# A decoder block on eight cores: attention steps at fixed joints between products, PSUM banks taken by the order in which they are left, and two x buffers

### What is the reference?

```python
h = modulate(rmsnorm(x, norm1_w[l]), shift1, scale1)        # shift, scale, gate: silu(c) @ w_ada + b_ada
q, k, v, g, lr, cb, cc, cx, ga, gb = jnp.split(h @ w_in[l], SPLIT_IDX, axis=-1)
log_a = jax.nn.log_sigmoid((lr @ w_gate_up[l] + b_gate[l]).astype(jnp.float32)) / GATE_TAU
o = gla_chunked(qh, kh, vh, lah)                            # 4 heads, d_k 128, d_v 256, causal, decaying state
o = rmsnorm(o, gla_norm_w[l]).reshape(B, S, GLA_DV).astype(x.dtype)
y_a = (o * jax.nn.silu(g)) @ w_proj_a[l]
u = cc * cx
y_b = (cb * causal_depthwise_conv(u, conv_w[l])) @ w_proj_b[l]
z = jax.nn.sigmoid(ga) * y_a + jax.nn.sigmoid(gb) * y_b
x = x + gate1[:, None, :] * (z @ w_out[l])
h2 = modulate(rmsnorm(x, norm2_w[l]), shift2, scale2)
x = x + gate2[:, None, :] * (jnp.square(jax.nn.relu(h2 @ w_mlp1[l])) @ w_mlp2[l])
return rmsnorm(x, final_norm_w)                             # BATCH 4, SEQ 4096, D 1024, D_FF 4096
```

### What does the change do?

The list of steps is written anew. Attention steps stand at fixed places between the products of the next tile (`among`) instead of being woven by cost: scores and state update before product j, output two or three products later, normalization one further, transpose later still. Gates stand three products behind `lr`; transposes of the next tile stand among products, not in one row, and so do the MLP's. In the first half the float32 part of q and k of the first block becomes steps of its own (`qf`, `kf`) which fill the front. In the second half x has two buffers, tiles are loaded and normalized one tile further ahead, the key weights are loaded behind the adaLN weights and the second tile of x, and the first key products (`k0`) come after the adaLN products. A bank is taken by whose last reader comes first in the list of steps, not in turn. Some evictions change between ACT and DVE.

```diff
-    def __init__(self):
-        self.n, self.free, self.held, self.at = 0, [()] * 8, set(), {}
+    def __init__(self, place):
+        self.place, self.free, self.held, self.at = place, [()] * 8, set(), {}
     def take(self, w, key, *frees, hold=False):
-        while self.n % 8 in self.held:
-            self.n += 1
-        b = self.n % 8
-        self.n += 1
+        left = [max([self.place[f] for f in self.free[b]], default=-1) for b in range(8)]
+        b = min((b for b in range(8) if b not in self.held), key=lambda b: left[b])
         for name, value in self.free[b]:
             w.wait_ge(name, value)
         self.free[b], self.at[key] = frees, b
...
         self.NW = 4 if first else 5
+        self.NX = 1 if first else 2
         self.plan = weight_plan()
...
             return "a" if (i[0] in (0, 3, 6) if self.first else i[0] // 2 % 2 == 0) else "d"
         if kind == "hT0":
-            return "a" if i[0] in (2, 6) else "d"
+            return "d"
         if kind == "cast":
-            return "d" if i[0] == "q" or i[1] % 3 else "a"
+            return "d" if i[1] % 3 else "a"
         if kind == "xtr":
-            return "a" if i[1] % 4 == 3 or (i[0] < self.NP and i[1] % 2) else "d"
+            return "a" if i[1] % 3 != 1 or (i[0] < self.NP and i[1] % 2) else "d"
         if kind == "ktp":
...
     def gate_steps(self, u):
-        out = [(0.25, ("gate", u, h)) for h in range(4)]
-        if u >= self.NP:
-            out.append((0.0, ("dec", u)))
-        return out
+        return [("gate", u, h) for h in range(4)]
...
         out += [("lr0",)]
         if self.first:
             out += [("cast", "k", kc) for kc in range(8)]
-        out += [("k0", h) for h in range(4)]
-        out += [("ada", 0), ("load", 6), ("ada", 1), ("load", 7), ("shb",)] if self.first else [
-            ("ada", 0), ("ada", 1), ("xload", 1), ("shb",)]
         if self.first:
-            out += [("xload", 1)] + [("h32", kc) for kc in range(8)]
-        out += [("lr", 0)] + [st for _, st in self.gate_steps(0)]
-        if self.first:
-            out += [("hT0", kc) for kc in range(8)]
+            out += [("k0", h) for h in range(4)]
+            out += [("ada", 0), ("load", 6), ("ada", 1), ("load", 7), ("shl",), ("xload", 1)] + [("h32", kc) for kc in range(8)]
+            out += [("lr", 0), ("kf", 0), ("kf", 1), ("shb",)]
+            for hd in range(4):
+                out += [("gate", 0, hd), ("cast", "q", 2 * hd), ("cast", "q", 2 * hd + 1)]
+            out += [("kf", 2), ("kf", 3)] + [("hT0", kc) for kc in range(8)]
         else:
-            out += [("hTh",), ("e2", 0)]
-            for s in range(self.seq[1].n):
-                out += [("sq", 1, s)]
-            for s in range(self.seq[1].n):
-                out += [("xs", 1, s)]
-            out += [("xload", 2)]
+            sq, xs = self.norm(1)
+            tr = [("xtr", 1, kc) for kc in range(8)]
+            out += [("ada", 0), ("ada", 1), ("shl",), ("xload", 2), ("lr", 0)] + self.gate_steps(0) + [("hTh",)] + sq + [("e2", 0)] + xs
+            out += [("xload", 3), ("shb",), ("k0", 0), ("kp", 0, 0)] + tr[0:4] + [("k0", 1), ("kp", 0, 1), ("ktp", 0, 0)] + tr[4:8]
+            out += [("k0", 2), ("kp", 0, 2), ("ktp", 0, 1), ("lr", 1), ("k0", 3), ("kp", 0, 3), ("ktp", 0, 2)] + self.gate_steps(1)
         return out
+    def norm(self, u):
+        n = self.seq[u].n
+        return [("sq", u, s) for s in range(n)], [("xs", u, s) for s in range(n)]
     def past_steps(self, i):
+        gs = self.gate_steps(i + 1)
+        sq, xs = self.norm(i + 3) if i < 3 else self.norm(6) if i == 4 else ([], [])
+        tr = [("xtr", i + 2, kc) for kc in range(8)] if i < 4 else []
         if i:
+            out = [("lr", i + 1), ("kp", i, 0), ("kp", i, 1), ("ktp", i, 0)] + gs[0:2] + [("kp", i, 2), ("ktp", i, 1)] + gs[2:4]
+            out += [("kp", i, 3), ("ktp", i, 2)] + sq
         else:
+            sq2, xs2 = self.norm(2)
+            out = sq2 + xs2 + [("xload", 4)]
+        if i + 1 < self.NP:
+            out.append(("e2", i + 1))
+        out += [("m", i, 0, 0), ("ktp", i, 3)] + tr[0:2] + [("m", i, 0, 1)] + tr[2:4] + [("m", i, 1, 0)] + tr[4:6] + [("m", i, 1, 1)] + tr[6:8]
         if i == 0:
+            out += sq
+        out += xs + [("m", i, 2, 0), ("m", i, 2, 1), ("m", i, 3, 0), ("m", i, 3, 1)]
+        if i + 5 <= 7:
+            out.append(("xload", i + 5))
         if i < 2:
+            out.append(("load", 5 + i, i + 2))
         elif i == 2:
...
+    def among(self, products, t, per, late=()):
+        put = {1: list(late)}
+        for s in range(self.main[t].n):
+            j = round(s * per)
+            o = j + (3 if s == 0 and per > 4 else 2)
+            up = [("U", t, s)] if self.main[t].s0 + s < self.NS - 1 else []
+            for k, steps in ((j, [("A", t, s)] + up), (o, [("O", t, s)]), (o + 1, [("N", t, s)]), (max(o + 2, j + round(per) + 1), [("T", t, s)])):
+                put.setdefault(k, []).extend(steps)
+        out = []
+        for i, steps in enumerate(products):
+            out += put.pop(i, []) + steps
+        return out, [st for i in sorted(put) for st in put[i]]
     def dense_steps(self, t):
         T = self.main[t]
         u = self.NP + t
         nx = u + 1 if t + 1 < self.NT else None
         nn = u + 2 if t + 2 < self.NT else None
+        tr = [("xtr", nx, kc) for kc in range(8)] if nx else []
+        sqs = [("sq", nn, s) for s in range(self.seq[nn].n)] if nn else []
+        xss = [("xs", nn, s) for s in range(self.seq[nn].n)] if nn else []
+        out = [[(k, t, h)] for h in range(4) for k in ("q", "k")]
+        out += [[("v", t, n, s)] for n in range(2) for s in range(T.n)]
+        for h in range(4):
+            out[2 * h + 3].append(("ktr", t, h))
+        out[2].append(("dec", u))
         if nx is None:
+            j = self.plan.index(("c", 0)) + (0 if self.first else 1)
+            out[7] += [("load", j), ("load", j + 1)]
+            return out
+        if nn and (self.first or nn > 7):
+            out[0].append(("xload", nn))
+        for kc in range(8):
+            out[kc].append(tr[kc])
         gs = self.gate_steps(nx)
+        out.insert(9, [("lr", nx)])
+        for i, st in enumerate(sqs):
+            out[8 + i].append(st)
+        out[12] += xss[0:2] + gs[0:2]
+        out[13] += xss[2:] + gs[2:]
+        return out
...
+    def first_dense(self):
+        T, nx, nn = self.main[0], self.NP + 1, self.NP + 2
+        vs = [[("v", 0, n, s)] for n in range(2) for s in range(T.n)]
+        sq = lambda a: [("sq", a, s) for s in range(self.seq[a].n)]
+        xs = lambda a: [("xs", a, s) for s in range(self.seq[a].n)]
+        tr = [("xtr", nx, kc) for kc in range(8)]
+        gs = self.gate_steps(nx)
+        out = [[("qf", h)] for h in range(4)] + [[("k", 0, h)] for h in range(4)]
+        out += [[("q", 0, h), ("ktr", 0, h)] for h in range(4)]
+        out[8].append(("dec", self.NP))
+        out[5] += sq(nx)[0:2]
+        out[7] += sq(nx)[2:]
+        out[9] += xs(nx)[0:2]
+        out[10] += xs(nx)[2:] + [("xload", nn)]
+        for i in range(4):
+            vs[1 + i] += tr[2 * i:2 * i + 2]
+        vs.insert(5, [("lr", nx)])
+        vs[4] += sq(nn)[0:2]
+        vs[5] += sq(nn)[2:]
+        vs[6] += xs(nn)
+        vs[7] += gs[0:2]
+        vs[8] += gs[2:]
+        return out + vs
...
         for i in range(self.NP):
             out += self.past_steps(i)
-        d0 = self.dense_steps(0)
+        flat = lambda groups: [st for g in groups for st in g]
         if self.first:
-            out += [st for _, st in d0]
+            out += flat(self.first_dense())
         else:
-            out += [("ks",)] + [st for _, st in d0[0:12]]
-            out += weave(d0[12:], self.s0_steps())
+            d0 = self.dense_steps(0)
+            out += [("ks",)] + flat(d0[0:8]) + weave([(1.8, st) for st in flat(d0[8:])], self.s0_steps())
+        late = []
         for t in range(1, NT):
-            out += weave(self.gla_steps(t - 1), self.dense_steps(t))
+            d = self.dense_steps(t)
+            got, late = self.among(d, t - 1, len(d) / self.main[t - 1].n, late)
+            out += got
         jc = self.plan.index(("c", 0))
         nxt = [jc + 2 if self.first else jc + 3]
...
-            for t in range(NT):
-                cps.append((5.2, ("cv", m, t)))
-            cps += [(0.01, st) for st in more()]
-            if m == 0:
-                cps.append((0.01, ("cbm",)))
-            cps.append((1.9, ("ada", 4 + m)))
-            cps += [(0.01, st) for st in more()]
-            if m == 5:
-                cps.append((0.01, ("a2",)))
-        n = next(i for i, (_, st) in enumerate(cps) if st[0] == "cv" and st[1] == 2)
-        out += weave(self.gla_steps(NT - 1), cps[0:n]) + [st for _, st in cps[n:]]
+            cps += [[("cv", m, t)] for t in range(NT)]
+            cps[-1] += more() + [("ada", 4 + m)] + more() + ([("a2",)] if m == 5 else [])
```

(179 more changed lines are left out.)

40 lines of the change are left out of this document (7 added, 33 removed).

### What did one profiled run look like?

The page is one execution under the profiler, slowest core; times in us unless marked ns, Lnnn a source line. Parts: engine busy times, 40 slices in busy tenths (PEclk is TensorE's granted clock), DMA queues, the critical chain, the costliest instruction groups (busy, mean ns, idle before and its releaser), DMA issues.

```text
span 1356.0 us, 20654 instructions; the slowest of 8 cores (1335.9 to 1356.0 us)
## 1 busy us (share of the span) xinstructions
PE 1249.9 (92%) x7099; PEld 664.1 (49%) x7099; DVE 732.2 (54%) x1238; ACT 417.0 (31%) x958; POOL 93.8 (7%) x135
## 2 busy tenths in 40 slices
PE   3688787897999999999999999979999999999996
PEld 2454454444555555555555544534444544544453
DVE  4535655555656654333323366646656666564776
ACT  4326545432222133211111144531121211213443
POOL 3002232231000000000000000000000000000000
PEclk9889998899999999999999999979999999999998
DMA  9911000063253441112211550030330033033122
GB/s 220 221 47 48 24 24 1 1 140 55 55 95 69 84 96 32 31 32 50 45 31 32 171 156 1 1 78 1 63 62 1 1 63 63 1 63 63 63 93 111
DMA packets 16172, 84.44 MB, mean 62 GB/s; under 512 B 2128, under 2 KB 2224, under 8 KB 10432
## 3 DMA queue, kind: packets, MB, share of 16 engines
q0 software_dynamic: 8208, 56.66, 21.1%
q1 hardware_dynamic: 7712, 26.13, 5.3%
q10 hardware_dynamic: 144, 0.26, 0.1%
HBM read 124.40 MB, written 8.91 MB: 98 GB/s over the span
## 4 chain that ended last, share of the span: by engine, by line
PE 85%; DMA 4%; DVE 4%; ACT 3%; issue 3%; POOL 0%; DVEq 0%; POOLq 0%; ACTq 0%
PE psf L704 81%; DMA wsl_a<-w 2%; DMA w32k_a<-w_k 2%; PE psf L997 1%; DMA wsl_a<-w_conv 0%; ACT xnb_a L1123 0%; ACT on_a L1330 0%; PE psf L1000 0%; DVE Bt_a L1601 0%; PE psf L823 0%; ACT Bt_a L1223 0%; DVE xnb_a L1496 0%; PE psf L1009 0%; PE psf L829 0%; PE psf L1060 0%
## 5 line engine op out<-in xcount | busy, mean ns | idle before, releaser
L704 PE MATMUL psf<-hT_a,wsl_a 128*128 128x384 bf16 (+1 forms) x3488 | 668.8, 348 | 16.2 <-ACT on_a L1330 5.8
L704 PEld LDWEIGHTS psf<-hT_a,wsl_a 128*128 128x128 bf16 x3488 | 340.9, 98 | 315.5 <-issue 26.0
L704 PE MATMUL psf<-wsl_a,aT_a 128*128 128x512 bf16 (+1 forms) x1096 | 242.7, 382 | 6.3 <-DMA wsl_a<-w 4.7
L1402 ACT ACTIVATE t_a<-psf 128x384 f32<-128x384 f32 (+1 forms) x160 | 84.3, 532 | 317.2 <-PE psf L704 292.9
L704 PEld LDWEIGHTS psf<-wsl_a,aT_a 128*128 128x128 bf16 x1096 | 107.9, 99 | 136.4 <-issue 12.8
L1842 DVE TENSOR_TENSOR aT_a<-t_a 128x384 bf16<-128x384 f32 (+1 forms) x144 | 88.0, 613 | 125.6 <-ACT t_a L1402 125.6
L1809 DVE TENSOR_TENSOR t_a<-t_a,psf 128x384 f32<-128x384 f32 (+1 forms) x80 | 48.6, 608 | 158.6 <-ACT t_a L1374 158.6
L1850 DVE TENSOR_TENSOR t_a<-psf,g2b_a 128x512 f32<-128x512 f32 x134 | 92.5, 691 | 48.5 <-PE psf L704 48.5
L1374 ACT ACTIVATE t_a<-psf 128x384 f32<-128x384 f32 (+1 forms) x80 | 42.6, 533 | 188.5 <-PE psf L704 188.4
L1852 DVE TENSOR_TENSOR x_a<-x_a,t_a 128x512 f32<-128x512 f32 x134 | 92.8, 693 | 13.9
L1977 POOL TENSOR_SCALAR S_bf_a<-S_a,dec 128x256 bf16<-128x256 f32 x64 | 58.7, 933 | 211.0 <-DVE S_a L1740 190.9
(11 more groups left out here) (183 smaller groups left out, 991.9 us busy)
## 6 DMA issues: line engine op xcount, KB each, us to landing
wsl_a<-w POOLq DMA_DIRECT2D x16, 1024.0 KB, 11.0
wsl_a<-w_ada POOLq DMA_DIRECT2D x12, 1024.0 KB, 11.2
x_a<-x_cur SPq DMA_DIRECT2D x17, 512.0 KB, 5.8
wsl_a<-w_merge POOLq DMA_DIRECT2D x8, 1024.0 KB, 8.7
out<-x_a SPq DMA_DIRECT2D x15, 512.0 KB, 2.7
xb_a<-x_cur SPq DMA_DIRECT2D x13, 512.0 KB, 5.9
wsl_a<-w_conv POOLq DMA_DIRECT2D x8, 768.0 KB, 6.8
xb_a<-x_cur POOLq DMA_DIRECT2D x4, 512.0 KB, 5.5
```

The costliest lines, as they stand in the source:

```text
L704: ins = e.matmul(out=out, lhsT=l, rhs=r, start=i == 0, stop=i == len(terms) - 1)
L1402: e.activation(out=r_, in_=psf[bank[st]][:, 0:n], func=AF.Relu).then_inc(S["a_r"], 1)
```

### What were the times without the change?

| | before |
|---|---|
| time, median of 3 | 1357.89 us (1356.4 to 1357.98) |
| profiled execution, its own time | 1357.53 us |
| its span, slowest core (6) | 1356.0 us |
| spans of the even cores (first half) | 1352.0, 1354.7, 1353.1, 1356.0 us |
| spans of the odd cores (second half) | 1335.9, 1340.2, 1338.8, 1337.5 us |
| core 6: PE, DVE, ACT busy | 1249.9, 732.2, 417.0 us |
| core 6, 80 to 320 us: PE busy | 195.1 of 240 us |
| core 6, 350.98 to 806.6 us of the chain of waits | PE alone |
| a product of 8 matmuls of 512 columns in the chain | 1.73 us |

### What was expected?

TensorE on core 6, in the first half ending at 1356.0 us, was taken as the bound: 25 us of waits won, perhaps 5 us of small ones, 4 us back, about -26 us, giving 1330 us, range 1309 to 1348.

### Did it help?

Run time went down by 5.4%.

The changed kernel takes 1278.3, 1280.06 and 1280.63 us, and 1294.8 us in the profiled execution; the ratio to the kernel before, which counts all four, is 0.9456, with a 95% interval of 0.9387 to 0.9525. That is 74 us less than 1357.3 us (1 - 0.9456, times 1357.3), where 27 us were forecast; the first three alone are 77 to 79 us less.

A forecast was written before the change was run, and what follows sets the result against it.

The forecast's parts named there:

- The mechanism: On core 6 TensorE is the bound; it waits for work that the old order puts too close to its input.
- the waits of the first half: Core 6's named TensorE waits, 36.9 us in all, 25 us of them taken as won; small similar waits perhaps 5 us.
- four waits: Core 6: masked scores 15.9 us, split low-rank tile ahead of gates 10.7, normalized output 5.8, MLP's first transposes 4.5.
- 5 us for all others: Small waits of the same kind on the first half, evictions of transposes and casts, perhaps 5 us won.
- come from VectorE's queue: The scores' longest wait on core 6, 7.0 us, is not covered by two to three products between (3.4 to 5.2 us).
- The second half: Core 3, ending at 1340.2 us, was estimated to gain 25 us and end near 1315 us, below the first half.
- a wait of 28.7 us for adaLN weights: Second half: TensorE waits at one weight load, which the change issues before the key weights, with key products moved behind.
- the gates' 24.6 us: Second half: TensorE loses 24.6 us to the same gates as in the first half; part of the 25 us estimate.
- The way to the other side: Second half's key weights, behind another 2 MB of x, cost some 25 us beyond what moved products hide: 1365 us; slower 0.08.
- one wait of 4.5 us: Core 6, first half: TensorE's wait for the MLP's first transposes, counted within the 36.9 us.

### Why was the prediction right in direction and wrong in size?

The forecast was 1330 us (1309 to 1348), set by the first half, with the second near 1315 us; the kernel takes about 1283 us (0.9456 times 1357.3), and the second half sets the end. The mechanism was named rightly: TensorE bounds the kernel and loses time where a step stands too close to its input, and the new order moves the two apart. The main cause of the time is the order of the steps (with it alone, banks still taken in turn, the kernel takes 1283.9 us): TensorE stands still for 53.4 us less on a core of the first half and for 44.3 us less on one of the second, and the same matmuls then take 25.9 and 14.4 us less at a higher granted clock. Three sizes were wrong.

- **The first mis-sized term, the waits of the first half.** The prediction took two thirds of four waits (scores, gates, normalized output, MLP transposes; 36.9 us) as won, since a wait of 7.0 us would not fit under two or three products of 1.7 us, and 5 us for all others. The runs show nearly all of the four won, and some 17 us of the others: on core 0, of the first half, TensorE's idle time fell by 53.4 us, from 104.5 to 51.1 us, and the waits for scores from 16 us to 1.0 us. The step that failed is that the scores' waits "come from VectorE's queue", used as a limit: the change reorders that queue as well. The 7.1 us were not the mask's own work (0.68 us) but the gates' scans and the next tile's normalization standing ahead of it, and the new order within a tile takes them out of the way. That order alone, put into three tiles of the old kernel's first half, brings its cores from 1354.2 to 1326.8 us and the waits for masks to 5.5 us. The distance of the gates weighs most of what was undone alone: with all four gates directly behind the low-rank product, which is closer than in the old kernel, the changed kernel takes 1316 to 1319 us instead of 1280 (19 us more on the first half's cores, 35 us on the second's).
- **The clock, a term that the sum did not have.** Every wait was priced at its own length. But the same 7099 matmuls of core 0 took 1247.5 us before and 1221.6 us after, 25.9 us less, at a granted clock of 0.973 and 0.996; before, a product behind a wait of 7.13 us ran at about half of 2.4 GHz (granted clock 0.53; 3.49 instead of 1.73 us). So for each 2 us of waits won on core 0, 1 us came on top (53.4 and 25.9 us); on core 1, of the second half, it was 1 us for each 3 (44.3 and 14.4 us), and with the new order within a tile alone, in the old kernel, 2 us for each 3 (16.0 and 10.8 us). Products of no use put into two kinds of these waits in the old kernel, with the order of the steps left alone, point the same way: TensorE stood still for 18.3 us less and all other matmuls took 7.9 us less. The Trainium skill says of TensorE that its default state is throttled and that activity releases the throttle (TensorE: Matmul & The Clock Gate, "Part 1: The HAM clock gate"). These traces agree in direction.
- **The second half.** About 25 us were forecast, from a wait of 28.7 us for adaLN weights and the gates' 24.6 us; its cores fell by 60 us (1336.8 to 1276.8 us). The first wait is that of the very first product, from the start of the program, and the new order of the loads did not shorten it: 29.3 us after. So half of what this sum stood on was not there to win; that the rest more than made up for it was luck. The gates' wait fell from 24.6 to 4.9 us, and that for scores, which the sum left out, from 17.7 to 2.7 us; with all four gates directly behind the low-rank product, 35 us return.
- **The way to the other side** was a wait of some 25 us for the key weights, now behind more of x. It exists, with 8.2 us on core 1, and is far outweighed by the rest.

Of the other parts, each undone alone: the fixed joints of attention are worth 4 us on the first half and nothing of the time (1280.4 us with attention woven by cost); the bank choice 8 us on the first half and 4 us on the second (14 us on the first half when put alone into the old kernel); the spread of the MLP's transposes 13 us on the first half, where the prediction had priced one wait of 4.5 us. The parts overlap, so these do not add up to the whole. The 15.4 us by which core 0's first mask comes earlier are read from the trace; which piece of the new front gives them was not tried apart. Nor were the second x buffer and the new load order of the second half, so what they are worth stays open.

### What carries over to other kernels?

Look up what stands ahead of a short step in its own engine's queue, not how long the step takes: a 0.68 us mask held TensorE for 7.1 us, and moving the work ahead of it, not the mask, took most of such waits away (16 to 5.5 us with that order alone). When waits of TensorE are removed, also count what the rows show its matmuls lost to the clock: here a third to two thirds as much again. Where two halves of a program end close together, price each by itself, and check whether a long wait lies at the start, where no reordering behind it can help.

### What did the runs show of the hardware?

Taking PSUM banks in turn instead of by their last reader's place costs 8 us on the first half's cores though 8 banks are there. The Trainium skill advises to rotate through banks (Perfetto Trace Analysis, "Matmuls"). These runs show that the order of rotation matters too.
